# Prompt attention from the last query tile to the first with the convolution's norm inside it, and the pool layer's group product by column chunks

**Profile.** The page is one execution under the profiler, slowest core; times in us unless marked ns, Lnnn a source line. Parts: engine busy times, 40 slices in busy tenths (PEclk is TensorE's granted clock), DMA queues, the critical chain, the costliest instruction groups (busy, mean ns, idle before and its releaser), DMA issues.

```text
span 2761.3 us, 43440 instructions
## 1 busy us (share of the span) xinstructions
PE 2534.8 (92%) x16341; PEld 2344.0 (85%) x16341; DVE 1685.5 (61%) x2503; ACT 792.1 (29%) x1190; POOL 1209.5 (44%) x825
## 2 busy tenths in 40 slices
PE   7995867899999999999999989789989999999994
PEld 7995535566598899999999988789889999999993
DVE  5999665566436855555555568744965555555555
ACT  3122442333404332222222232221532222222223
POOL 4335330000021566666666663222556666666651
PEclk9997987999999999999999999889999999999997
DMA  4117720000020111111111111100011111111101
GB/s 161 63 46 184 207 98 1 1 1 1 35 88 20 43 39 48 47 49 46 48 47 46 46 54 39 47 31 27 24 43 46 46 49 46 49 49 50 46 31 65
DMA packets 105984, 145.13 MB, mean 53 GB/s; under 512 B 28766, under 2 KB 69214, under 8 KB 105822
## 3 DMA queue, kind: packets, MB, share of 16 engines
q1 hardware_dynamic: 85934, 124.97, 14.3%
q10 hardware_dynamic: 16880, 11.54, 1.4%
q0 software_dynamic: 3072, 7.35, 1.0%
HBM read 134.88 MB, written 13.07 MB: 54 GB/s over the span
## 4 chain that ended last, share of the span: by engine, by line
PE 74%; DVE 19%; ACT 4%; issue 2%; DMA 1%; SPq 0%; POOL 0%; ACTq 0%; DVEq 0%; POOLq 0%
PE PS L1246 32%; PE PS L842 10%; DVE CA L2026 7%; PE PS L1344 6%; PE PS L1349 6%; PE PS L1348 6%; PE PS L1206 4%; DVE Y L2461 1%; PE PS L1192 1%; PE PS L1176 1%; PE PS L1196 1%; PE PS L1264 1%; DVE BM L2319 1%; DVE Y L2423 1%; PE PS L909 1%
## 5 line engine op out<-in xcount | busy, mean ns | idle before, releaser
L755 POOL TENSOR_TENSOR SLL<-RAWQ,SLH 128x512 fp32r<-128x512 f32 x296 | 482.7, 1637 | 437.0 <-ACT SLH L1726 437.0
L1726 ACT ACTIVATE SLH<-RAWQ 128x512 fp32r<-128x512 f32 x296 | 186.4, 632 | 845.3 <-PE PS L1246 431.7
L2553 DVE TENSOR_TENSOR Y<-Y,PS 128x364 f32<-128x364 f32 (+1 forms) x480 | 254.7, 531 | 214.4 <-PE PS L1349 213.1
L701 POOL CAST WH<-RAW 128x1024 fp32r<-128x1024 f32 x42 | 57.9, 1377 | 707.6 <-DMA RAW<-wst 370.7
L1344 PE MATMUL PS<-HH,SLH 128*128 128x364 f32 (+1 forms) x960 | 319.7, 333 | 14.9 <-DVE Y L2551 14.4
L1349 PE MATMUL PS<-HH,SLL 128*128 128x364 f32 (+1 forms) x960 | 316.2, 329 | 0.0
L1348 PE MATMUL PS<-HL,SLH 128*128 128x364 f32 (+1 forms) x960 | 316.1, 329 | 0.0
L842 PE MATMUL PS<-XH,WH 128*128 128x364 f32 (+2 forms) x984 | 222.5, 335 | 48.8 <-DVE XL L1987 13.9
L842 PE MATMUL PS<-XL,WH 128*128 128x364 f32 (+2 forms) x984 | 221.1, 333 | 0.0
L842 PE MATMUL PS<-XH,WL 128*128 128x364 f32 (+2 forms) x984 | 219.8, 332 | 0.0
L842 PEld LDWEIGHTS PS<-XH,WH 128*128 128x128 f32 x984 | 174.0, 193 | 51.3 <-issue 27.4
(11 more groups left out here) (438 smaller groups left out, 6030.2 us busy)
## 6 DMA issues: line engine op xcount, KB each, us to landing
RAWQ<-wst SPq DMA_DIRECT2D x264, 256.0 KB, 2.6
RAW<-wst SPq DMA_DIRECT2D x42, 512.0 KB, 3.5
XRAW<-xT SPq DMA_DIRECT2D x8, 546.0 KB, 9.5
Y<-xT SPq DMA_DIRECT2D x8, 546.0 KB, 7.5
yT<-Y ACTq DMA_DIRECT2D x3, 1456.0 KB, 9.7
KVP<-cache POOLq DMA_DIRECT2D x32, 128.0 KB, 4.7
KVP<-cache SPq DMA_DIRECT2D x32, 128.0 KB, 4.6
win_old<-win_past SPq DMA_DIRECT2D x1, 4032.0 KB, 17.8
```

The costliest lines, as they stand in the source:

```text
L755: pool.tensor_tensor(lo[:, :], raw[:, :], hi[:, :].bitcast(F32), ALU.subtract).then_inc(op_ready, 1)
L1726: act.activation(dst[:, :], src[:, :], ACT.Copy).then_inc(op_hi, 1)
L2553: ins = dve.tensor_tensor(y, y, acc, ALU.add)
```

**Old kernel.**

| | value |
|---|---|
| median of 3 runs | 2765.84 us (2760.82 to 2767.89) |
| the profiled execution | 2763.19 us, span 2761.3 us |
| PE busy | 2534.8 us (92%) |
| DVE busy | 1685.5 us (61%) |
| ACT busy | 792.1 us (29%) |
| POOL busy | 1209.5 us (44%) |
| longest chain | PE 74%, DVE 19%, ACT 4% |

**Computes.**

```python
def block(args):                                   # one tile of 128 queries, each key/value group
    qi, gt, i = args
    t = qpos0 + i * qb + jnp.arange(qb)
    p_c = _masked_softmax(s_c, m_c, (-1,))         # compressed keys, also rank the blocks
    _, idx = lax.top_k(score, n_top)               # 8 chosen blocks of 64 keys, all causal
    p_s = _masked_softmax(s_s, m_s, (-2, -1))
    p_w = _masked_softmax(s_w, m_w, (-1,))         # window of 512 keys
    return gt[..., 0:1] * o_c + gt[..., 1:2] * o_s + gt[..., 2:3] * o_w
...
c = lax.conv_general_dilated(ue, conv_w, ...) + conv_b
c = jax.nn.silu(_layer_norm(c, cln_g, cln_b))
out = jnp.concatenate([o_a, c], axis=-1) @ w_out
...
def _pool_mixer(...):
    u = x @ w_in
    # running means over the last 2, 4, 8, 16 rows, one width for each quarter of the features
    d = jnp.concatenate(means, axis=-1) - u
    z = jnp.einsum('bsgc,gce->bsge', d, w_grp).reshape(B, S, D_C) * scale
    return z @ w_out, ...
```

**Change tried.** Three things change. The queries are taken from tile 7 down to tile 0. The mean and variance products of the convolution's norm, its centring and its squares leave the stretch ahead of prompt attention and become units ("cm", "cv") of the phases 1 to 4; the squares go to space of the keys, the splits of queries and keys start right after the samples, and GpSimd's clearing of QLM[0] comes ahead of its copies of the keys. In the pool layer the group product is done by chunk of columns, each part in a bank of its own out of eight in turn; the first two tiles that it reads have their high parts in a new tile DH and their low parts in place in the tile UP, and ScalarE's and VectorE's work on parts is woven between the splits of later tiles.

```diff
+        def tile_of(m):
+            return QT_N - 1 - m // G
...
-        steps = [(m, kind, kb) for m in range(N_PH) for kind in (WINDOW, SELECTED) for kb in key_blocks(m // G, kind)]
+        steps = [(m, kind, kb) for m in range(N_PH) for kind in (WINDOW, SELECTED) for kb in key_blocks(tile_of(m), kind)]
...
+            conv = [("cv", m - 2)] if 2 <= m < 2 + NCH else []
+            conv += [("cm", m - 1)] if 1 <= m < 1 + NCH else []
...
+                todo = [("ov", m - 1, WINDOW)] + ahead[:1] + [("ov", m - 1, SELECTED)] + outs + [("cmpv", m)] + ahead[1:] + conv
...
-            for src, dst, ready in TWICE:
+            for n, (src, dst, ready) in enumerate(TWICE):
+                if n == G:
+                    pool.wait_ge(q_lo, 2 * G + 1)
+                    pool.memset(QLM[0][HALF[1], :, :].bitcast(F32), 0.0).then_inc(q_twice, 1)
                 pool.wait_ge(q_hi, ready)
                 pool.tensor_copy(dst, src.bitcast(F32)).then_inc(q_twice, 1)
-            pool.wait_ge(q_lo, 2 * G + 1)
-            pool.memset(QLM[0][HALF[1], :, :].bitcast(F32), 0.0).then_inc(q_twice, 1)
...
-            pe.wait_ge(s_ms, 4)
-            conv_norm()
...
+                elif kind == "cm":
+                    for k in range(CT):
+                        mm = pe.matmul(PS[:, b, 0:CH], ones_c, CA[:, k, m * CH:(m + 1) * CH], start=(k == 0), stop=(k == CT - 1))
+                elif kind == "cv":
+                    pe.wait_ge(ln_sq, m + 1)
+                    for k in range(CT):
+                        mm = pe.matmul(PS[:, b, 0:CH], ones_c, SQC[k], start=(k == 0), stop=(k == CT - 1))
...
+            def group(e):
+
                 n, g = AT_GRP + e // 2, POOL_ORDER[2 * e] // 2
                 pe.wait_ge(dl_done, 4 * e + 4)
-                pe.wait_ge(free["inc"], 2 + KT)
-                for m in range(2):
-                    pe.wait_ge(free["grp"], 2 * e + m + 1)
-                    tile(n, n % RING, m, "grp", col=(e % 2) * 512 + m * 256, ks=range(2 * g, 2 * g + 2),
-                         release=(e % 2 == 1 and m == 1))
-            pe.wait_ge(zl_done, 8)
+                pe.wait_ge(w_split, n + (1 + RING))
+                for c in range(NCH):
+                    for m in range(2):
+                        i = group_part(e, c, m)
+                        if i == 0:
+                            pe.wait_ge(free["inc"], 1 + KT)
+                        if i == 5:
+                            pe.wait_ge(free["inc"], 2 + KT)
+                        if i >= 8:
+                            pe.wait_ge(zl_done, i - 7)
+                        for q, k in enumerate((2 * g, 2 * g + 1)):
+                            hi, lo = weight(n % RING, (e % 2) * 512 + m * 256 + q * P)
+                            n_col, high, lows = group_operands(e, k, c)
...
-            for e in range(KT):
-                if e < KT - 1:
-                    pooled_rows(e)
-                if e == KT - 2:
-                    pooled_rows(KT - 1)
+            for e in range(KT - 1):
+                pooled_rows(e)
                 pooled_means(e)
-                if e == KT - 2:
-                    pooled_low(0)
-                    pooled_low(1)
-            for e in range(2, KT):
-                pooled_low(e)
...
+            pooled_low(0)
+            pooled_low(1)
+            pooled_rows(KT - 1)
+            pooled_low(2)
+            pooled_low(3)
+            mixed_low(0, 0)
+            mixed_low(0, 1)
+            pooled_low(4)
+            pooled_low(5)
+            mixed_low(0, 2)
+            mixed_low(1, 0)
+            mixed_low(1, 1)
+            pooled_means(KT - 1)
+            pooled_low(6)
+            pooled_low(7)
+            mixed_low(1, 2)
+            for e in range(2, 4):
+                for c in range(NCH):
+                    mixed_low(e, c)
```

More of the change, by code:

```diff
@@ L108 @@
 XHI_ALL = 26
-LNB = (0, 3, 5, 8, 10)
+LNB = (0, 0, 2, 5, 7)
 SCALED = (0, 0, KT, KT * 4, KT * 5)
@@ L314, in build @@
     POUT = place("POUT", [P, KT, 9, PH], F32, s_at + size(2, PUW))
-    assert s_at + size(2, PUW) + size(KT, 9, PH) <= end - size(NCH, CH) - size(2 * KT) - 256
-    SQC = place("SQC", [P, CT, CH], F32, pb_at)
+    DH = place("DH", [P, 2, T], F32R, s_at + size(2, PUW) + size(KT, 9, PH))
+    UPL = place("UPL", [P, KT, PUW], F32R, r_f)
+    assert s_at + size(2, PUW) + size(KT, 9, PH) + size(2, T) <= end - size(NCH, CH) - size(2 * KT) - 256
+    SQC = [kv("ks")[:, k * CH:(k + 1) * CH] for k in range(NCH)] + [kv("kw")[:, 0:CH]]
     MX = place("MX", [P, R, MR], F32, pb_at + size(CT, CH))
@@ L356, in build @@
         full = {s: sem(f"full_{s}") for s in ("in", "out", "inc", "grp", "outc")}
-        free = {s: sem(f"free_{s}") for s in ("in", "out", "inc", "grp", "outc")}
+        free = {s: sem(f"free_{s}") for s in ("in", "out", "inc", "outc")}
         hist_loaded = sem("hist_loaded")
@@ L393, in build @@
         ms_hi = sem("ms_hi")
-        ln_in, ln_mean, ln_cent, ln_sq = sem("ln_in"), sem("ln_mean"), sem("ln_cent"), sem("ln_sq")
+        conv_root, ln_mean, ln_cent, ln_sq = sem("conv_root"), sem("ln_mean"), sem("ln_cent"), sem("ln_sq")
         ln_var, ln_ve, ln_sqrt, ln_norm = sem("ln_var"), sem("ln_ve"), sem("ln_sqrt"), sem("ln_norm")
@@ L451, in build @@
                 outs = [("out", m // G - 1)] if m % G == 0 else []
-                todo = [("ov", m - 1, WINDOW)] + ahead[:1] + [("ov", m - 1, SELECTED)] + outs + [("cmpv", m)] + ahead[1:]
+                todo = [("ov", m - 1, WINDOW)] + ahead[:1] + [("ov", m - 1, SELECTED)] + outs + [("cmpv", m)] + ahead[1:] + conv
             n = last_step[m, SELECTED] - first_step[m, WINDOW]
@@ L474, in build @@
         AT_ROWS = [HD, 0]
-        HIGHS = [(QT[HALF[g], :, 0:NP_TOK], QQ[g][HALF[g], 0:R, 0:NP_TOK]) for g in range(G)] + \
+        HIGHS = [(QT[HALF[g], :, 0:NP_TOK], QQ[g][HALF[g], 0:R, 0:NP_TOK]) for g in (1, 0)] + \
             [(kv(name)[HALF[g], 0:NP_TOK], KE[b][g][HALF[g], :]) for b, name in enumerate(("ks", "kw")) for g in range(G)] + \
@@ L479, in build @@
             [(ATC[:, AC_CAUS:AC_CAUS + P], CAUSR[:, :]), (ATC[:, AC_WM:AC_WM + P], FARR[:, :]), (ident, IDR[:, :])]
-        TWICE = [(QQ[g][HALF[g], 0:R, 0:NP_TOK], QQ[g][HALF[1 - g], 0:R, 0:NP_TOK], g + 1) for g in range(G)] + \
+        TWICE = [(QQ[g][HALF[g], 0:R, 0:NP_TOK], QQ[g][HALF[1 - g], 0:R, 0:NP_TOK], 2 - g) for g in (1, 0)] + \
             [(KE[b][g][HALF[g], :], KK[b][g][HALF[g], :], G + 2 * b + g + 1) for b in range(2) for g in range(G)]
-        LOWS = [(QT[HALF[g], :, 0:NP_TOK], QQ[g][HALF[g], 0:R, 0:NP_TOK], QLM[g][HALF[g], :, 0:NP_TOK], G) for g in (1, 0)] + \
+        LOWS = [(QT[HALF[g], :, 0:NP_TOK], QQ[g][HALF[g], 0:R, 0:NP_TOK], QLM[g][HALF[g], :, 0:NP_TOK], 2 - g) for g in (1, 0)] + \
             [(kv(name)[HALF[g], 0:NP_TOK], KE[b][g][HALF[g], :], KK[b][g][HALF[1 - g], :], G + 2 * b + g + 1)
@@ L486, in build, with group_part, group_bank, group_columns @@
         N_STORES = []
+        def group_part(e, c, m):
+            return 2 * (NCH * e + c) + m
+        def group_bank(i):
+            return (6 + i) % 8
+        def group_columns(c):
+            return slice(c * CH, (c + 1) * CH) if c < NCH - 1 else slice(2 * CH, T)
         block = ctx.enter_context(nc.Block())
@@ L934, in late_var @@
                 mm.then_inc(ln_var, 1)
[L936 to L944, removed]
             def var(sq, ones, nk, b, c):
@@ L950, in var @@
                 mm.then_inc(ln_var, 1)
[L952 to L956, removed]
             def wide_mean(L, c):
@@ L1131, in _ @@
             turn_out(3)
-            pe.wait_ge(s_ms, 4)
-            conv_norm()
             def unit(item):
                 kind, m = item[0], item[1]
-                i, g = (m // G, m % G) if kind != "out" else (m, 0)
+                i, g = (tile_of(m), m % G) if kind != "out" else (m, 0)
                 u, b = unit_of[item], unit_banks(item)
@@ L1184, in scores @@
                 m, kind, kb = steps[n]
-                i, g = m // G, m % G
+                i, g = tile_of(m), m % G
                 if n >= 2:
@@ L1214, in _ @@
             pe.wait_ge(ue_zeroed, 4)
-            pe.wait_ge(ln_ve, NCH)
             for item in maxima(0):
@@ L1394, in _, with group_operands @@
             project("inc", AT_INC, KT, after_norm=2)
-            for e in range(4):
+            def group_operands(e, k, c):
+                n_col = CH if c < NCH - 1 else ENDS
+                if e:
+                    at = slice(c * CH, c * CH + n_col)
+                    return n_col, XH[:, k, at], [(slice(0, n_col), XL[:, k, at])]
+                j = POOL_ORDER.index(k)
+                high = DH[:, j, c * CH:c * CH + n_col]
+                if c < NCH - 1:
+                    return n_col, high, [(slice(0, CH), UPL[:, k, PH + c * CH:PH + (c + 1) * CH])]
+                samples = UPL[:, k, PUP:].rearrange("p (b u) -> p b u", b=SB)[:, :, PH:]
+                return n_col, high, [(slice(0, LAST), UPL[:, k, PH + 2 * CH:PUP]), (slice(LAST, ENDS), samples)]
```

(152 more changed lines are left out.)

**Outcome.** Faster: a run takes 0.7% less time than it did.

The changed kernel takes 2745.54 us (median; 2743.68 to 2746.43) against 2763.8 us before in the same comparison: a ratio of 0.993, with a 95% interval of 0.9916 to 0.9945. It is faster by about 18 us, where 39 us were forecast, and lies above the forecast range. The profiled execution took 2746.12 us, with a span of 2744.2 us.

A forecast was written before the change was run, and what follows sets the result against it. Prompt attention's middle was taken as bound by TensorE, the stretch ahead of it and the pool layer by waits for VectorE. Attention minus 13 us and pool layer minus 26 us gave minus 39 of 2765.84: 2727 us, range 2711 to 2743.

The forecast's parts named there:

- Pool layer: From the last input projection tile to the output projection: group products without waits, output projection after about 31 us, minus 26 us.
- Ahead of attention: Between the samples' end and the first attention matmul: clearing and splits start some 12 us earlier, so does attention, minus 13 us.
- The norm's products inside attention: In prompt attention's TensorE-bound part: the norm's mean and variance products cost 15 us there, an estimate.
- The slow start: Attention's early small tiles, TensorE partly idle at a low clock: long dense phases first raise it at once, minus 20 us.
- The first maxima: At attention's start with the largest tile first: maxima of 1024 keys, hidden by nothing, cost 5 us more.
- The strongest way to the other side: Last six phases: VectorE's chain bounds, attention ends 30 us later, pool gives only 20 back, 2776 us; chance of slower 0.03.

**Why the prediction was wrong: the norm costs more inside attention than it frees ahead of it.**

The direction was right and the size was not: 39 us were forecast and 18 us measured. What makes the kernel faster is the pool layer, whose stretch is 24 us shorter. What takes a large part of it back, and the main cause of the miss, is the moving of the convolution's norm into attention: it was forecast to cost 2 us net (13 us less ahead of attention, 15 us more inside) and costs some 13 to 17 us (in the profiled executions 7.2 us less ahead and 22.2 us more inside, in the reversed order). With the pool layer and the reversed order changed but the norm left ahead of attention, the kernel takes 2729.19 us; with the norm moved as well it takes 2745.54 us. With the tiles first to last the same move takes the kernel from 2735.07 to 2748.7 us. It loses in either order. Two steps failed there, the durations of the splits ahead of attention and the price of the products inside it; a third, smaller one is what the reversed order gives back.

- **Pool layer, forecast minus 26 us: right.** From VectorE's start on the last projection tile to the output projection it took 56.9 us before and 32.9 us after, minus 24 us. The forecast had TensorE go on without a gap and then wait some 6 us for VectorE's splits of the last two tiles; it goes on without a gap and waits 3.8 and 1.8 us, together 5.6 us. With the pool part alone the kernel takes 2735.07 us against 2764.9 us before, 29.8 us less, so this part by itself gives more than the whole change. Its stretch accounts for 25.0 us of that (31.9 us in that kernel); the rest was not traced.
- **Ahead of attention, forecast minus 13 us: the start was right, the durations were not.** The stretch became 7.2 us shorter. VectorE starts to clear the keys 13.0 us earlier, counted from the end of the samples, but the forecast kept the old durations of what follows. Now VectorE's two splits of the queries run at the same time as GpSimd's copies of them and take 7.71 and 7.70 us, against 4.42 us each when GpSimd wasn't copying. GpSimd's copies take 3.59 and 7.68 us. With the two copies on ScalarE the splits are back at 4.42 us, TensorE's first attention matmul waits 6.6 us less, the stretch is 13.8 us shorter than before, as forecast, and the kernel takes 2736.29 us. By the medians that is still 7 us more than with the norm left ahead of attention (their intervals overlap a little); in the profiled executions 21.5 us more inside attention stand against 13.6 us less ahead of it, so the move loses even then. The numbers fit two engines taking turns: GpSimd copies from 380.90 to 384.49, VectorE's split then needs its 4.4 us and ends at 388.77, and GpSimd's second copy its 3.6 us and ends at 392.24. The Trainium skill, "SBUF — State Buffer", section "Who interferes with whom", says that a VectorE instruction with two SBUF inputs contends with a GpSimd instruction that reads SBUF, and not with one that only writes it. The traces agree: beside a copy the split takes 7.7 us, and beside a clearing of 3.73 us, which only writes, it stays at 4.42 us. The same happened once more behind it: VectorE's four splits of the keys now run beside GpSimd's copies of keys and take 2.9 us more, while the four clearings of the keys no longer run beside copies and take 2.2 us less (4.96 against 7.15 us).
- **The norm's products inside attention, forecast plus 15 us: too small.** In the reversed order attention is 22.2 us longer with them (371.20 against 349.00 us). TensorE is busy for 16.8 us more (326.43 against 309.61 us), near the forecast. The other 5.4 us are new idle time. The forecast counted the products and left out what their place does. The six units (a unit is one small piece of work that is put between the steps of a phase) stand at the end of their phases' lists, and a list is spread over a fixed number of steps, so the other units of the phase, which wait for VectorE's answers, come closer together. In the four phases that hold the products TensorE waits 5.7 us for VectorE; in the same four phases without them it waits 0.5 us, as the blocks below show. These four phases take 115.4 us instead of 94.4 us, 21.0 us of the 22.2.
- **The slow start, forecast to give back 20 us: 13 us measured.** Apart from the first maxima, attention is 12.9 us shorter when the tiles go from last to first with the norm outside. The forecast had the long phases raise the clock at once, and took most of the low clock's cost and of the idle time at the start as something that disappears. But with the longest phase first the granted clock still stood at 0.50 and then 0.58 until 430 us, for the first 22 us of attention. TensorE's busy time falls by 4.5 us only (314.13 to 309.61 us), and the idle time moves with the short phases to the end, where the granted clock falls to 0.72 once more. The scaling of the convolution, which VectorE does in these phases, is only a small part of that: putting its nine steps elsewhere shortens the last six phases by 1.4 us (94.4 to 93.0 us) and leaves the time at 2729.01 us. What is left are TensorE's waits for VectorE's answers in the units themselves, read from the trace and not tested by a run.
- **The first maxima, forecast plus 5 us: right.** They take 16.1 us with the largest tile first and 10.4 us with the smallest.

Three terms missed: 5.8 us ahead of attention, 7.2 us for the norm's products, 7.1 us for the slow start, together 20.1 us of the 20.7 us by which the forecast was off; the pool layer's 2 us and what the other stretches vary by nearly cancel. The strongest way to the other side that the forecast named, an end of attention with waits and a low clock, was there in kind, but it costs less than the start gives back.

Two of VectorE's four splits of the keys, before and in the changed kernel:

```profile
401.74 2.47 DVE L2168 TENSOR_TENSOR KK<-KVX,KE 64x1024 fp32r<-64x1024 f32 x2
```

```profile
396.54 3.92 DVE L2225 TENSOR_TENSOR KK<-KVX,KE 64x1024 fp32r<-64x1024 f32 x2
```

The waits of TensorE in the four phases with the norm's products (the engine's line, who was waited for, us in total, times, longest), in the changed kernel:

```profile
PE PS L1174 <- DVE OC L2404: 3.0, 2, 1.5
PE PS L1159 <- DVE MX L2376: 2.0, 2, 1.0
PE PS L1181 <- DVE MX L2376: 0.7, 3, 0.3
```

And in the same phases with the norm left ahead of attention:

```profile
PE PS L1184 <- DVE OC L2427: 0.3, 2, 0.2
PE PS L1191 <- DVE MX L2399: 0.2, 1, 0.2
```

The largest of these waits can be followed in the program. In two of the four phases the unit that hands VectorE the last part of a query tile's output (OT) is followed by the unit that transposes the finished output (OC), which VectorE must first put together. Without the norm's units the list puts a step of attention between them; with the units added both fall behind the same step. First the changed kernel, then the one with the norm left ahead of attention:

```profile
541.54 0.60 PE L1163 MATMUL PS<-IDENT,OT 128*128 128x128 f32 x4
543.62 0.63 PE L1174 MATMUL PS<-IDENT,OC 128*128 128x128 f32 x4 [1.48 <-DVE OC L2404]
```

```profile
529.16 0.60 PE L1180 MATMUL PS<-IDENT,OT 128*128 128x128 f32 x4
529.60 1.02 PE L1221 MATMUL PS<-PT,VNAT 128*128 128x512 f32 x2
530.06 0.80 PE L1207 MATMUL PS<-XH,KK 128*128 128x512 f32 x1
530.70 0.39 PE L1211 MATMUL PS<-QLM,KE 128*128 128x512 f32 x1
531.25 0.63 PE L1184 MATMUL PS<-IDENT,OC 128*128 128x128 f32 x4 [0.16 <-DVE OC L2427]
```

From the start of the one to that of the other 2.1 us pass in both kernels. With the norm ahead of attention a step fills them; in the changed kernel TensorE idles for 1.48 us of them. Two such places make 3.0 of the 5.7 us. VectorE's centring of the convolution isn't what TensorE waits for there: it ended at 537.08.

What stays open: the other 2.7 us of waits, for the maxima (MX), are put down to the closer spacing by likeness only, and no kernel with another spacing was run. Nor was the norm tried inside attention with a spacing of its own.

**What to carry to other kernels.**

Work that stands in a stretch where the bounding engine idles anyway, while others prepare its operands, costs there only what it holds the others up (here 7.2 us, and some 14 us once the copies are out of the way); moved into a stretch that this engine bounds it costs its full time, and more if it crowds units that wait for each other (here 22.2 us). When a wait is removed and engines start together, take the durations of the instructions from rows in which the other engine was doing the same as it will do then. Turning an order round moves short, latency-bound phases and their low clock to the other end; count as gain only what becomes hidden.

**What the runs showed of the hardware.**

VectorE's split of 64x4096 with two inputs took 4.42 us alone, 7.71 us beside a GpSimd copy, and 4.42 us beside a GpSimd clearing; GpSimd's copy took 3.59 us first in line and 7.68 us second. VectorE's splits of 64x1024 took 1.2 us each with GpSimd idle and 1.9 us beside GpSimd copies of the same size. With the tiles reversed and the norm ahead of attention, TensorE ran at a granted clock of 0.50 and then 0.58, near the level of 1.2 GHz, for the first 22 us of attention (busy for 7.85 of the last 10 of them), at full clock (2.4 GHz) from 430 to 440 us, where it was busy for all 10 us, and at a mean of 0.72, between the two levels, in the last 25 us, where it was busy for 18.90 of 24.80 us.
